# Expert biases kept on chip: gate/up biases added in four row groups of TensorE, down biases added once through the gates

**Profiler page.** One profiled execution on the slowest core, in us unless ns is written; L12 is line 12 of the kernel. 1 busy time (PEld: TensorE's weight loads), 2 busy tenths in 40 slices (PEclk: granted clock), 3 DMA queues, 4 the chain that ended last, 5 costly groups with the idle time before them and its releaser, 6 DMA issues.

```text
span 1444.9 us, 15673 instructions
## 1 busy us (share of the span) xinstructions
PE 1394.6 (97%) x6385; PEld 652.2 (45%) x6385; DVE 312.6 (22%) x575; ACT 196.6 (14%) x333; POOL 84.6 (6%) x110
## 2 busy tenths in 40 slices
PE   6999999997999999999999999999999999999996
PEld 4757667645343443434343434434343434343432
DVE  2434365622021111111111112111111111111112
ACT  1134321210110101010101011110101011011101
POOL 4267200000000000000000000000000000000000
PEclk9999999996899998889999999998888999999987
DMA  9247450645668999999999999999998999999992
GB/s 313 85 147 235 129 197 0 252 149 215 238 243 339 369 371 369 373 369 371 390 354 374 363 377 400 403 390 374 370 373 369 372 389 388 376 367 373 367 375 84
DMA packets 92154, 447.61 MB, mean 310 GB/s; under 512 B 6298, under 2 KB 15942, under 8 KB 59221
## 3 DMA queue, kind: packets, MB, share of 16 engines
q1 hardware_dynamic: 85447, 427.35, 74.7%
q0 software_dynamic: 5632, 18.88, 4.2%
q10 hardware_dynamic: 1046, 0.97, 0.2%
HBM read 445.73 MB, written 1.68 MB: 310 GB/s over the span
## 4 chain that ended last, share of the span: by engine, by line
PE 94%; DVE 3%; ACT 1%; issue 1%; DMA 0%; ACTq 0%; DVEq 0%; SPq 0%
PE ps L949 33%; PE ps L997 17%; PE ps L910 10%; PE ps L960 5%; PE ps L786 4%; PE ps L970 2%; PE ps L759 2%; PE ps L1009 2%; PE ps L615 2%; PE ps L976 2%; DVE arena L1629 1%; PE ps L1017 1%; PE ps L502 1%; PE ps L633 1%; PE ps L1013 1%; PE ps L548 1%
## 5 line engine op out<-in xcount | busy, mean ns | idle before, releaser
L949 PE MATMUL ps<-arena 128*64 128x512 f32 x2048 | 481.2, 629 | 4.5 <-DVE arena L1629 4.4
L949 PEld LDWEIGHTS ps<-arena 128*64 128x64 f32 x2048 | 169.6, 145 | 312.6 <-issue 294.3
L997 PE MATMUL ps<-arena 128*64 128x512 f32 x1024 | 246.0, 642 | 1.5 <-ACT arena L1041 1.5
L1041 ACT ACTIVATE arena<-ps 128x512 f32<-128x512 f32 (+9 forms) x169 | 95.5, 583 | 515.1 <-PE ps L997 225.7
L997 PEld LDWEIGHTS ps<-arena 128*64 128x64 f32 x1024 | 76.8, 148 | 161.4 <-issue 155.1
L910 PE MATMUL ps<-arena 128*128 128x128 f32 (+1 forms) x768 | 142.7, 318 | 1.1 <-DVE arena L1591 1.1
L910 PEld LDWEIGHTS ps<-arena 128*128 128x128 f32 (+1 forms) x768 | 109.0, 195 | 44.0 <-issue 15.5
L1611 DVE TENSOR_SCALAR arena<-ps 128x512 f32<-128x512 f32 x32 | 22.1, 692 | 474.5 <-PE ps L949 474.5
L1212 ACT ACTIVATE arena<-arena 128x512 f32<-128x512 f32 x32 | 20.2, 631 | 507.6 <-DVE arena L1611 507.6
L1626 DVE TENSOR_TENSOR arena<-arena,ps 64x512 f32<-64x512 f32 x16 | 10.9, 679 | 282.3 <-PE ps L1013 282.3
L960 PE MATMUL ps<-arena 2*128 2x512 f32 x128 | 69.8, 690 | 0.0
(11 more groups left out here) (282 smaller groups left out, 881.1 us busy)
## 6 DMA issues: line engine op xcount, KB each, us to landing
arena<-in_w_gate_up SPq DMA_DIRECT2D x128, 2048.0 KB, 11.9
arena<-in_w_down SPq DMA_DIRECT2D x64, 2048.0 KB, 12.3
arena<-in_w_in SPq DMA_DIRECT2D x8, 1024.0 KB, 9.3
arena<-in_w_out SPq DMA_DIRECT2D x2, 2048.0 KB, 11.7
arena<-in_w_in SPq DMA_DIRECT2D x2, 1088.0 KB, 11.9
arena<-in_w_in SPq DMA_DIRECT2D x1, 2048.0 KB, 23.8
arena<-in_consts SPq DMA_DIRECT2D x1, 1096.0 KB, 7.8
arena<-in_w_uq SPq DMA_DIRECT2D x1, 768.0 KB, 15.0
```

Of the source, the lines that this page charges most:

```text
L949: m = mm(ps[SL * e:SL * e + SL, b, :], xg[:, 2 * c + kk, SL * e:SL * e + SL], w[e][:, kk, b, :], start=(c == 0 and kk == 0), stop=(c == 3 ...
L997: m = mm(ps[SL * e:SL * e + SL, u, :], hidT[:, 4 * c + kk, SL * e:SL * e + SL], w[e][:, kk, u, :], start=False, stop=(c == 1 and kk == 3), ...
L1041: return act.activation(out, in_, ACT.Copy)
```

**Old kernel.**

| | us |
|---|---|
| median of 3 runs | 1432.55 (1426.91 to 1435.67) |
| span of the profiled execution | 1444.9 |
| PE busy | 1394.6 (97%) |
| L949 gate/up matmuls, 2048 instructions | 481.2 |
| L997 down matmuls, 1024 | 246.0 |
| L960 gate/up bias matmuls, 128 | 69.8 |
| L970 down bias matmuls, 64 | 38.0 |
| DMA, mean over the span | 310 GB/s, 447.61 MB |

**Reference program.**

```python
def moe(h, w_router, b_router, w_gate_up, b_gate_up, w_down, b_down):
    ...
    logits = (t @ w_router + b_router).astype(jnp.float32)
    top_v, top_i = lax.top_k(logits, TOP_K)
    gates = jax.nn.softmax(top_v, axis=-1)
    ...
    def expert_block(args):
        xb, ei = args
        gu = xb @ w_gate_up[ei] + b_gate_up[ei]
        gate = jnp.minimum(gu[:, :D_FF], SWIGLU_LIMIT)
        up = jnp.clip(gu[:, D_FF:], -SWIGLU_LIMIT, SWIGLU_LIMIT)
        act = gate * jax.nn.sigmoid(gate * SWIGLU_ALPHA)
        return ((up + 1.0) * act) @ w_down[ei] + b_down[ei]
    yp = lax.map(expert_block, (xp.reshape(n_blocks, MOE_BLOCK, D), blk_e)).reshape(cap, D)
    y = jax.ops.segment_sum(yp[dest] * g_s[:, None].astype(yp.dtype), tok_s, num_segments=T)
```

**Patch.** All gate/up bias rows are loaded once, cut into four blocks of 512 columns, block b at partitions 32b to 32b+31 (one row for each expert). VectorE makes, once for each pair, a 128x128 selector that is 1 where the row's expert is that of the column's slot. The four bias matmuls then read 32 rows each, from four row groups, and write four different PSUM banks. The two down bias matmuls of each pair go away; in the last pair six matmuls of transposed gates with all 32 down bias rows open the combine's accumulation. The gates are transposed once, in the first pair. The arena grows by 2000 words for each partition and the scratch of the dynamic DMA is set to 8192.

```diff
@@
-            def load_gu_bias(p, n):
-
-                sp.wait_ge(slot_free[0], 2 * n + 1)
-                for dst, col in ((b_gate, 0), (b_up, D)):
-                    sp.dma_start(dst, a["b_gate_up"][0, bass.ds(2 * p, 2), col:col + D]).then_inc(in_bias, 16)
-
-            def load_down_bias(p):
-                sp.dma_start(b_down, a["b_down"][0, bass.ds(2 * p, 2), :]).then_inc(in_b_down, 16)
-
             def pair_weights(p, n):
-                load_gu_bias(p, n)
-                load_slots(p, n, range(NSLOT))
-                load_down_bias(p)
-                load_slots(p, n, range(NSLOT, 2 * NSLOT))
...
+                load_slots(p, n, range(2 * NSLOT))
...
+            for b in range(4):
+                sp.dma_start(b_gu[32 * b:32 * b + NE, :], a["b_gate_up"][0, :, 512 * b:512 * b + 512]).then_inc(in_bias, 16)
+            sp.dma_start(b_down, a["b_down"][0]).then_inc(in_b_down, 16)
@@
+                if first:
+                    for t in range(NT):
+                        m = mm(ps[32:32 + NE, 4, P * t:P * t + P], gates[:, t, :], ident, start=True, stop=True)
@@
                     if c == 0:
-                        pe.wait_ge(in_bias, 32 * n + 32)
+                        pe.wait_ge(in_bias, 64)
                         for b in range(4):
-                            row = b_gate if b < 2 else b_up
-                            mm(ps[:, b, :], half[1], row[:, 512 * (b % 2):512 * (b % 2) + 512], start=False,
-                               stop=False, skip_group_check=True)
+                            q = slice(32 * b, 32 * b + NE)
+                            mm(ps[:, b, :], pick_bias[q, :], b_gu[q, :], start=False, stop=False,
+                               skip_group_check=True)
@@
                 pe.wait_ge(gate_ready, 2 * n + 2)
-                pe.wait_ge(in_b_down, 16 * n + 16)
-                for u in range(2):
-                    mm(ps[:, u, :], half[2], b_down[:, 512 * u:512 * u + 512], start=True, stop=False,
-                       skip_group_check=True)
                 pe.wait_ge(y_added, 3 * n + 3)
@@
+                    if last and c == 1:
+
+                        pe.wait_ge(in_b_down, 16)
+                        pe.wait_ge(hid_ready, 2 * n + 2)
+                        for t in range(2):
+                            for u in range(2):
+                                mm(ps[:, 2 + 2 * t + u, :], gatesT[:, t, :], b_down[:, 512 * u:512 * u + 512],
+                                   start=True, stop=False, skip_group_check=True)
+                        for u in range(2):
+                            mm(ps[32 * u:32 * u + 32, 6, :], gatesT[:, 2, 0:32], b_down[:, 512 * u:512 * u + 512],
+                               start=True, stop=False, skip_group_check=True)
@@
-                                   w[e][:, kk, u, :], start=False, stop=(c == 1 and kk == 3),
+                                   w[e][:, kk, u, :], start=(c == 0 and kk == 0), stop=(c == 1 and kk == 3),
@@
+            def choose_bias(p):
+
+                dve.tensor_scalar(pick_bias, const["slot_of"], const["expert_of"][:, p], None, ALU.is_equal)
@@
+                if ahead:
+                    choose_bias(bass.ds(p + 1, 1))
                 dve.wait_ge(pe_hidT, 2 * n + 2)
@@
-    nc = bacc.Bacc("TRN2", target_bir_lowering=False, num_devices=1)
+    nc = bacc.Bacc("TRN2", target_bir_lowering=False, num_devices=1,
+                   dynamic_dma_scratch_size=SCRATCH)
```

More of the change, by code:

```diff
@@ L49 @@
 NEG = -1.0e30
+ARENA = 55200
+SCRATCH = 8192
 CONST = {}
@@ L56 @@
          ("diag", NB * H), ("headsel", H), ("mod32", 1), ("block", 4))
-for _name, _n in FRONT + (("ident", P), ("half", P), ("before", P), ("iota", PASSES * SL), ("valid", NT)):
+for _name, _n in FRONT + (("ident", P), ("slot_of", P), ("expert_of", NP), ("before", P), ("iota", PASSES * SL), ("valid", NT)):
     CONST[_name] = (_at, _n)
@@ L67, in sem @@
             return ctx.enter_context(nc.semaphore(name))
-        arena = ctx.enter_context(nc.sbuf_tensor("arena", [P, 53200], F32))
+        arena = ctx.enter_context(nc.sbuf_tensor("arena", [P, ARENA], F32))
         ps = ctx.enter_context(nc.psum_tensor("ps", [P, 8, 512], F32))
@@ L78, in take @@
             top[0] += n
-            assert top[0] <= 53200, top[0]
+            assert top[0] <= ARENA, top[0]
             return start
@@ L201, in build @@
         y_last = at(take(512), 512)[0:64, :]
-        b_gate, b_up, b_down = x[32:34, 2, :], xn[32:34, 2, :], xn[64:66, 2, :]
+        b_down = x[32:32 + NE, 2, :]
+        gatesT = xn[32:32 + NE, 2, 0:NT * P].rearrange("p (t n) -> p t n", t=NT)
+        b_gu = at(take(512), 512)
+        pick_bias = at(take(P), P)
         assert 4 * D + NT * P <= 2 * KD * T
@@ L214, in build @@
         ident = const["ident"]
-        half = [const["half"][r:r + 2, :] for r in (0, 32, 64)]
         in_x, in_const, in_vec, in_g2 = sem("in_x"), sem("in_const"), sem("in_vec"), sem("in_g2")
@@ L345, in load_slots @@
                     load(p, c, slot[s], in_chunk[s])
-            def load_gu_bias(p, n):
-                sp.wait_ge(slot_free[0], 2 * n + 1)
-                for dst, col in ((b_gate, 0), (b_up, D)):
-                    sp.dma_start(dst, a["b_gate_up"][0, bass.ds(2 * p, 2), col:col + D]).then_inc(in_bias, 16)
-            def load_down_bias(p):
-                sp.dma_start(b_down, a["b_down"][0, bass.ds(2 * p, 2), :]).then_inc(in_b_down, 16)
-            def pair_weights(p, n):
-                load_gu_bias(p, n)
-                load_slots(p, n, range(NSLOT))
-                load_down_bias(p)
-                load_slots(p, n, range(NSLOT, 2 * NSLOT))
-            load_gu_bias(0, 0)
+            def pair_weights(p, n):
+                load_slots(p, n, range(2 * NSLOT))
             load_slots(0, 0, range(4))
@@ L374, in _ @@
             load(0, 7, spare[1], in_wo[1])
-            load_down_bias(0)
             for c in range(3):
@@ L379, in _ @@
             load_slots(0, 0, range(9, 12))
[L380 to L383, removed]
+            load_slots(1, 1, range(3, 2 * NSLOT))
             with sp.Fori(2, NP) as p:
@@ L912, in gather, with pair @@
                 m.then_inc(pe_gather, 1)
-            def pair(n, extra, ahead, first=False):
+            def pair(n, extra, ahead, first=False, last=False):
                 if extra:
@@ L1008, in pair @@
                 for t in range(2):
-                    mm(ps[:, 2 + 2 * t, :], pickT[:, t, :], ye[:, 0:512], start=True, stop=True)
+                    mm(ps[:, 2 + 2 * t, :], pickT[:, t, :], ye[:, 0:512], start=not last, stop=True,
+                       skip_group_check=last)
                 pe.wait_ge(ye_ready, 2 * n + 2)
@@ L1013, in pair @@
                     m = mm(ps[32 * u:32 * u + 32, 6, :], pickT[:, 2, 0:32], ye[:, 512 * u:512 * u + 512],
-                           start=True, stop=True)
+                           start=not last, stop=True, skip_group_check=last)
                 m.then_inc(pe_comb, 1)
                 for t in range(2):
-                    m = mm(ps[:, 3 + 2 * t, :], pickT[:, t, :], ye[:, 512:D], start=True, stop=True)
+                    m = mm(ps[:, 3 + 2 * t, :], pickT[:, t, :], ye[:, 512:D], start=not last, stop=True,
+                           skip_group_check=last)
                     m.then_inc(pe_comb, 1)
@@ L1023, in _ @@
                 pair(p, False, True)
-            pair(NP - 1, False, False)
+            pair(NP - 1, False, False, last=True)
             pe.wait_ge(most_ready, 1)
@@ L1201, in take_gathered, with pair @@
                 copy(xg, ps[:, 6:8, :].rearrange("p b (k s) -> p (b k) s", k=4)).then_inc(xg_ready, 1)
-            def pair(n, extra, ahead):
+            def pair(n, extra, ahead, first=False):
                 if extra:
@@ L1208, in pair @@
                 copy(pickT, ps[:, 7, 0:NT * P].rearrange("p (t n) -> p t n", t=NT)).then_inc(pickT_ready, 1)
+                if first:
+                    copy(gatesT, ps[32:32 + NE, 4, 0:NT * P].rearrange("p (t n) -> p t n", t=NT))
                 for u in range(2):
@@ L1227, in _ @@
             take_gathered(1)
-            with act.Fori(0, NP - 1) as p:
+            pair(0, False, True, first=True)
+            with act.Fori(1, NP - 1) as p:
                 pair(p, False, True)
@@ L1602, in pair @@
                 if extra:
+                    choose_bias(bass.ds(p, 1))
                     choose(bass.ds(2 * p, 2), n + 1, first)
@@ L1634, in _ @@
             dve.sem_inc(y_added, 3)
+            choose_bias(slice(0, 1))
             choose(slice(0, 2), 1, slice(0, SL))
@@ L1707, in constants @@
     put("fold_hi", (row % R == np.arange(P) % R) & (row >= NO))
-    put("half", (row % 32 < 2) & (np.arange(P) // SL == row % 32))
+    put("slot_of", np.arange(P) // SL)
+    put("expert_of", row % NE - 2 * np.arange(NP))
     put("before", row < np.arange(P))
```

**Estimate beforehand.** TensorE was taken to bound the expert stage, with loads close behind: 4.1 us a pair, 66 us in 16 pairs, against some 4.6 us in the last pair and about 1 us of transposes, 60 us less: 1372 us, between 1346 and 1407.

**After the run.** New time over old: 0.9357, so faster.

The changed kernel takes 1344.16 us in the median against 1434.11 us before on the same chip (the median of four runs, one more than in the table of the kernel before): 90 us less. The ratio is 0.9357 (95% interval 0.931 to 0.9404), or 6.4% less. The forecast was 1372 us, with a range of 1346 to 1407. One of the four runs of the changed kernel took 5435.45 us, and one of the first experiment's four 4590.95 us, for a reason that stays open: the medians count them (without them they are 1343.27 and 1372.20 us), the ratios leave them out.

The account below looks back on a forecast made before the run.

Parts of the forecast that it names:

- the sign: Whole kernel: faster by over 1%, chance 0.94; within 1%, 0.04; slower by over 1%, 0.02.
- TensorE sets the pace before: Expert stage: TensorE busy without a gap through a pair, 66.4 us each, while loads wait for slots it frees.
- The matmul terms: Each pair: gate/up bias falls from 3.69 to 0.92 us, down bias of 1.85 us goes; 4.6 us less at full clock.
- The five matmul times added to the last pair: Last pair: five matmul times, some 4.6 us, stand against the gain.
- The clock: Expert stage: at clock 0.79, 96 matmuls take 23.51 instead of 20.82 us, so a pair's mean saving is nearer 4.9 us.
- The forecast's way to a slower end: Expert stage: denser matmuls hold the clock at 0.79 throughout, pair 67.2 us, end near 1451 us; slower by over 1%, chance 0.02.
- The 59.5 us: Slower case: a pair at full clock, taken 1.13 times to give 67.2 us at clock 0.79.
- The loads: Each pair: 25.2 MB at 425 GB/s take 59.2 us; with the ring idling at times, a pair counts 62.3 us.

Follow-up runs that it names:

- the first experiment: The kernel before with its bias matmuls reading 128 rows instead of two, selector zero in the other 126, none removed: 1372.82 us, ratio 0.9574.

**Why the prediction had the sign right and the size wrong.**

**The main cause.** In the kernel before, the granted clock of TensorE fell from 2.4 to 1.2 GHz behind 26 of the 32 stretches of matmuls that read two rows, for up to some 7 us each; in the pair shown in 2 us windows the engine was busy without a gap. Letting the same bias matmuls read 128 rows, with zeros in the selector and no matmul saved, kept the clock at 1.00 through the pairs and brought 1434 us down to 1372.82, that is 61 of the 90 us. The remaining 29 us, to 1344.16, go with matmul time: the bias matmuls became shorter or went away, and a pair fell from 62.35 to 60.24 us, where the weight loads set the pace.

**TensorE sets the pace before: right.** The forecast had TensorE, and not the loads, as the limit of a pair. With the bias matmuls over 128 rows, which held the clock, a pair took 62.35 us with TensorE busy for 99.18 of 100 us.

**The matmul terms: right, but for what came behind one.** The forecast was 0.92 us for the gate/up bias in four row groups and 1.85 us for the down bias that goes from every pair; measured were 1.08 us against 3.63 before, and 1.82 us. The five matmul times added to the last pair, 4.6 us, were measured at 4.6 us (from 1309.42 to 1314.02 us). Behind them the clock fell, and the next 32 matmuls took 8.78 instead of 7.09 us, so that this term came to 6.3 us.

**The clock: the step that failed.** The forecast took the half-clock stretches as a factor on all matmul time (mean saving "nearer 4.9 us" instead of 4.6 us, so 0.3 us of a pair), which would shrink only in proportion to that time. In the trace they are events that follow the two-row matmuls: from the first gate/up bias to the last, a pair took (1376.88 - 374.11) / 15 = 66.85 us before and, with the bias over 128 rows, (1307.43 - 370.74) / 15 = 62.45 us, so about 4.4 us of each pair were the clock. By the medians, 61 us in 16 pairs, it is 3.8 us; the profiled execution of the kernel before spanned 1444.9 us, more than its median. The forecast also read a mean clock of 0.79 together with 96 matmuls that took 23.51 instead of 20.82 us, but the two stand at different times: over those 23.51 us the clock was 0.88, and 0.79 is the mean of the 16 us from 1310 us on. The falls were in the trace before: windows of 16 us blurred them into 0.79 and 1.00, and windows of 2 us over one pair show the fall beside the two-row matmuls. The forecast's way to a slower end, a clock held down by denser matmuls, is contradicted: TensorE busy for 99.18 of 100 us kept 1.00. The 59.5 us which it gave there for a pair at full clock is worked out from no row; TensorE's work came to 58.5 us.

The Trainium skill ("TensorE: Matmul & The Clock Gate", Part 1: The HAM clock gate) describes a gate between 1.2 and 2.4 GHz that follows how busy the engine has been, with idleness as what closes it. The two levels agree with the trace. Here the clock also fell on an engine that was busy for all of the 8 us around the fall, when its matmuls read few rows; this differs from the page, and the measurement decides.

**The loads: near, but too cautious.** The forecast took 59.2 us for the 25.2 MB of a pair as the bound and then counted 62.3 us, because the slot ring would idle whenever TensorE frees nothing. It did not idle: over 424 to 1240 us the loads ran at 416 GB/s, and a pair took 60.24 us. The wait for them is real: leaving the gate/up bias matmuls out altogether left the pair at 60.25 us and made the wait for the load 2.87 us instead of 1.70 in most pairs. Without that bound TensorE's work in the pair is 60.24 - 1.70 = 58.5 us, so of what the clock gave back the loads let only a part through. The difference between 62.3 and 60.24 us, 2.06 us in a pair and 33 us in 16, is more than the 28 us by which the forecast missed.

**Where the parts of the change stand.** The down half alone, with the two-row gate/up bias left in, took 1388.27 us. With the gate/up bias on chip but in one row group, its 32-row matmuls one after the other, the kernel took 1372.91 us, and the clock still fell behind 8 of 16 stretches. Two matmuls over two rows added to each pair of the changed kernel cost 19 us against as many over 128 rows, which cost nothing measurable (1361.05, 1342.10 and, with none added, 1344.16 us). What stays open is why a fall lasts 7 us in some places and 3.5 us in others, and why 6 of the 32 stretches before had none.

**What to carry to other kernels.**

When the granted clock of a gapless TensorE dips, look at it in windows of one or two microseconds beside the timeline, and see which matmuls run just before each dip; here they were those with two of 128 rows and, in half of the cases, those with 32 rows one after the other. Such matmuls cost more here than their own time. They could be padded with zeros to full rows without taking longer (3.63 and 1.82 us for the stretches, with two rows and with 128), or packed into row groups. When TensorE's work is cut, compare the new pair at once with the rate that the loads reached in their full stretches: where TensorE's work was below it, as here, a further cut only lengthened the wait (1.70 to 2.87 us).

**What the runs showed of the hardware that was not expected.**

- The clock halved on a busy engine: in the kernel before it fell at 1011 us while TensorE was busy for all of the 8 us around the fall. In the changed kernel 1.88 us of added matmuls over two rows were followed by about 3.5 us at 1.2 GHz in every pair but the last; 1.98 us of matmuls over 128 rows in the same place, with the same wait of 0.33 us behind them, by none.
- Zeros in the stationary operand did not matter: 126 of 128 rows of the selector were zero, and the clock stayed at 1.00.
- Four matmuls over 32 rows each took 1.08 us from four row groups and 3.63 us from one; behind the first the clock held in all pairs, behind the second in half of them.
- Falls go with idleness too: without the gate/up bias matmuls nine of TensorE's waits for a load took 2.85 to 2.87 us, and five falls to half clock appeared between 498 and 1225 us, each at such a wait, in about one of three pairs (the 32 matmuls after the wait at 860 us took 8.54 instead of 7.09 us). In the changed kernel 13 waits of 0.87 to 1.92 us had none behind them, and the longest, 2.16 us in the last pair, had one.
